# Output chunks of the second attention computed from high and low parts, for two of four head groups

### What is the reference?

```python
q, k, v = jnp.split(x @ w_in, [D_MODEL, D_MODEL + kvw], axis=-1)
...
logits = jnp.where(valid[None, :, None, None, None, :], logits + bias, NEG_INF)
probs = jax.nn.softmax(jnp.concatenate([logits, sink], axis=-1), axis=-1)[..., :-1]
o = jnp.einsum('bnkgij,bnjkd->bnikgd', probs.astype(vb.dtype), vb).reshape(B, S, D_MODEL)
return o @ w_out
...
x = layer_norm(alpha * x + h, ln_mix_g[i], ln_mix_b[i])
x = layer_norm(alpha * x + sq_relu_mlp(x, mlp_w1[i], mlp_w2[i]), ln_ffn_g[i], ln_ffn_b[i])
```

### What does the change do?

The chunks 4 to 7 of `swa_o` (head groups 2 and 3) are split into high and low parts and used by `w_form`. ScalarE writes the heads of these groups as a high part, and VectorE subtracts it from the bank for a low part (`heads_lo`). The splits are put into the lists of the two engines: on ScalarE chunks 4 and 5 ahead of the exponentials of group 0, chunk 6 ahead of `heads_out(0)`, chunk 7 ahead of `heads_out(2)`. Of the up chunks three (0 to 2) are now split ahead of the norm, chunk 3 and 4 inside it, where it was five on ScalarE and four on VectorE.

```diff
--- before.py
+++ after.py
@@ -74,6 +74,7 @@
 MASK_MORE = 4
 PROBS = 3
 FIRST_O, OPEN_O, FIRST = 4, 3, 4
+OUT_RAW = 2
 RAW_FIRST, RAW_OUT, RAW_LATE = 8, 3, 3
 TOK = WIN // 2
 LAST_DOWN = (0, 2, 1, 3)
@@ -93,7 +94,9 @@
 
     if chunk[0] == "w_o":
         return chunk[1] < 2 * FIRST_O
-    return chunk[0] in ("ple_w0", "gate0", "ple_w1", "swa_kv", "swa_o", "gate1") or (chunk[0] == "up0" and chunk[1] < FIRST)
+    if chunk[0] == "swa_o":
+        return chunk[1] < 2 * OUT_RAW
+    return chunk[0] in ("ple_w0", "gate0", "ple_w1", "swa_kv", "gate1") or (chunk[0] == "up0" and chunk[1] < FIRST)
 
 
 EARLY = 6
@@ -363,7 +366,9 @@
         raw_more = [window_room(f"raw_window{i}", i * CHW, [P, CHW]) for i in range(KT * 2 * WIN // CHW)]
         residual_room = region(KT * WIN)
         xres = residual_room("xres", 0, [P, KT, WIN])
-        lo_half = fixed("lo_half", [P, LO_SLOTS, WIN])
+        half_room = region(LO_SLOTS * WIN)
+        lo_half = half_room("lo_half", 0, [P, LO_SLOTS, WIN])
+        ot_low = half_room("ot_low", 0, [P, GROUPS - OUT_RAW, 2, OWN], F32R)
         mask_room = region(max(MASK_SLOTS * 2 * WIN + DV_T * WIN, 2 * CHW))
         masks = mask_room("masks", 0, [P, MASK_SLOTS, 2, WIN])
         sums_last = mask_room("sums_last", 0, [P, 2, WIN])
@@ -433,6 +438,7 @@
         gate1 = wide("gate1", 11 * D, [P, D])
         xg = wide("xg", 12 * D, [P, KT, WIN + 2])
         ot = wide("ot", 12 * D, [P, KT, OWN])
+        ot_high = wide("ot_high", 12 * D, [P, 2, GROUPS, OWN], F32R)
         acc = wide("acc", 14 * D, [P, D])
         pp1 = wide("pp1", 15 * D, [P, D])
 
@@ -503,8 +509,8 @@
         relu_done = sem("relu_done")
         g_sig, g_out = sem("g_sig"), sem("g_out")
         v_turned, q_out, qw_done = sem("v_turned"), sem("q_out"), sem("qw_done")
-        max_done, exp_done, scale_done, pt_done, ot_done = (
-            sem(n) for n in ("max_done", "exp_done", "scale_done", "pt_done", "ot_done"))
+        max_done, exp_done, scale_done, pt_done, ot_done, ot_lo = (
+            sem(n) for n in ("max_done", "exp_done", "scale_done", "pt_done", "ot_done", "ot_lo"))
         acc_set, mv_done, sd_done, x_normed, xt_hi, xt_lo = (
             sem(n) for n in ("acc_set", "mv_done", "sd_done", "x_normed", "xt_hi", "xt_lo"))
         hsq_done, ht_hi, ht_lo, gate_done, out_done, pp_done = (
@@ -1132,9 +1138,14 @@
             def swa_out(g, c, between=None):
 
                 pe.wait_ge(ot_done, g + 1)
-                mm = w_direct(outs[c], lambda kv: ot[:, kv * GROUPS + g, :], g == GROUPS - 1, between=between)
-                if g == GROUPS - 1:
-                    mm.then_inc(bank_full[outs[c]], 1)
+                if g >= OUT_RAW:
+                    mm = w_form(outs[c], 1, lambda kv: (ot_high[:, kv, g, :], ot_low[:, g - OUT_RAW, kv, :]), begin=False,
+                                end=g == GROUPS - 1, told=g == OUT_RAW and c == 0,
+                                lo_ready=lambda kv: pe.wait_ge(ot_lo, g - OUT_RAW + 1))
+                    if g == GROUPS - 1:
+                        mm.then_inc(bank_full[outs[c]], 1)
+                    return
+                mm = w_direct(outs[c], lambda kv: ot[:, kv * GROUPS + g, :], False, between=between)
 
             b = bank(("swa_q", 0))
             w_form(b, 4, query_left).then_inc(bank_full[b], 1)
@@ -1200,7 +1211,7 @@
             keep_busy(("x2_turn", 0), 10, idt)
             turn_x("x2_turn", 0, 0)
             b = bank(("up1", 0))
-            w_form(b, 4, xt_ready, told=True, lo_ready=xt_lo_ready,
+            w_form(b, 4, xt_ready, lo_ready=xt_lo_ready,
                    after={2 * c: lambda c=c: turn_x("x2_turn", 0, 1 + c) for c in range(3)}).then_inc(bank_full[b], 1)
             downs = [bank(("down1", c)) for c in range(2)]
 
@@ -1544,6 +1555,10 @@
 
             def heads_out(g):
                 job = ("heads", g)
+                if g >= OUT_RAW:
+                    act.activation(ot_high[:, :, g, :], ps[:, full(act, job), 0:2 * OWN].rearrange("p (kv s) -> p kv s", kv=2),
+                                   ACT.Copy).then_inc(ot_done, 1)
+                    return
                 act.activation(ot[:].rearrange("p (kv g) s -> p kv g s", kv=2)[:, :, g, :],
                                ps[:, full(act, job), 0:2 * OWN].rearrange("p (kv s) -> p kv s", kv=2), ACT.Copy).then_inc(ot_done, 1)
                 act.wait_ge(ot_done, g + 1)
@@ -1554,9 +1569,11 @@
             query(0)
             split(NTH["swa_q", 7])
             warm(ACT.Exp)
+            split(NTH["swa_o", 2 * OUT_RAW + 1])
             exps(0)
             query(1)
             turned_probs(0)
+            split(NTH["swa_o", 2 * OUT_RAW + 2])
             heads_out(0)
             exps(1)
             exps(2)
@@ -1564,12 +1581,12 @@
             heads_out(1)
             exps(3)
             turned_probs(2)
-            split(first_up)
+            split(NTH["swa_o", 2 * OUT_RAW + 3])
             heads_out(2)
             turned_probs(3)
-            split(first_up + 1)
+            split(first_up)
             heads_out(3)
-            split(first_up + 3)
+            split(first_up + 2)
 
             def root(n):
                 act.wait_ge(mv_done, n + 1)
@@ -1585,9 +1602,11 @@
                         act.sem_inc(free((name, c)), 1)
 
             warm(ACT.Sqrt)
+            root(0)
+            split(first_up + 3)
+            turned("x2_turn", [0])
             split(first_up + 4)
-            root(0)
-            turned("x2_turn", range(QUARTERS))
+            turned("x2_turn", range(1, QUARTERS))
             split(first_up + 5)
             for j in range(UPS + 1):
                 if j > 0:
@@ -2122,6 +2141,7 @@
                 biased(g)
                 maxima(g)
             scaled_probs(0)
+            split(NTH["swa_o", 2 * OUT_RAW])
             queries_out(1)
             biased(2)
             maxima(2)
@@ -2129,8 +2149,24 @@
             biased(3)
             scaled_probs(2)
             maxima(3)
+            split(NTH["swa_o", 2 * OUT_RAW + 1])
             scaled_probs(3)
-            split(first_up + 2)
+            split(NTH["swa_o", 2 * OUT_RAW + 2])
+
+            def heads_lo(g):
+                job = ("heads", g)
+                b = full(dv, job)
+                dv.wait_ge(ot_done, g + 1)
+                dv.tensor_tensor(ot_low[:, g - OUT_RAW, :, :], ps[:, b, 0:2 * OWN].rearrange("p (kv s) -> p kv s", kv=2),
+                                 ot_high[:, :, g, :].bitcast(F32), ALU.subtract).then_inc(ot_lo, 1)
+                dv.wait_ge(ot_lo, g - OUT_RAW + 1)
+                dv.sem_inc(free(job), 1)
+
+            heads_lo(2)
+            split(NTH["swa_o", 2 * OUT_RAW + 3])
+            split(first_up)
+            heads_lo(3)
+            split(first_up + 1)
 
             def token_norm(n, jobs, name):
 
```

### What does the profiler show before the change?

One profiled execution on the slowest core, in us unless ns is written; L12 is line 12 of the kernel. 1 busy time (PEld: TensorE's weight loads), 2 busy tenths in 40 slices (PEclk: granted clock), 3 DMA queues, 4 the chain that ended last, 5 costly groups with the idle time before them and its releaser, 6 DMA issues.

```text
span 654.5 us, 10085 instructions; the slowest of 8 cores (652.9 to 654.5 us)
## 1 busy us (share of the span) xinstructions
PE 648.8 (99%) x3792; PEld 587.9 (90%) x3792; DVE 459.8 (70%) x702; ACT 333.6 (51%) x535; POOL 60.8 (9%) x76
## 2 busy tenths in 40 slices
PE   9999999999999999999999999999999999999998
PEld 7888888999999999999999999999998657888864
DVE  4584452877628886787788887666287768999882
ACT  4432221466525544445377665555156567687742
POOL 0068461600000000000200000000000000000000
PEclk9999999999999999999999999999999999999999
DMA  8957426478721934799698576877298989999970
GB/s 258 309 164 230 101 96 112 124 204 228 230 83 55 287 128 129 219 285 263 157 303 279 181 234 197 259 227 227 79 295 263 326 296 308 335 329 322 335 258 32
DMA packets 40496, 143.19 MB, mean 219 GB/s; under 512 B 4800, under 2 KB 5616, under 8 KB 40448
## 3 DMA queue, kind: packets, MB, share of 16 engines
q1 hardware_dynamic: 38160, 135.55, 66.6%
q0 software_dynamic: 2288, 7.00, 4.6%
HBM read 141.22 MB, written 1.31 MB: 218 GB/s over the span
## 4 chain that ended last, share of the span: by engine, by line
PE 98%; DVE 1%; ACT 0%; issue 0%; DVEq 0%; ACTq 0%
PE ps L795 26%; PE ps L799 12%; PE ps L770 9%; PE ps L812 5%; PE ps L818 5%; PE ps L815 5%; PE ps L960 3%; PE ps L964 3%; PE ps L963 3%; PE ps L827 3%; PE ps L941 3%; PE ps L912 3%; PE ps L917 3%; PE ps L916 3%; PE ps L899 1%; PE ps L895 1%
## 5 line engine op out<-in xcount | busy, mean ns | idle before, releaser
L1283 ACT ACTIVATE wh<-raw 128x1024 fp32r<-128x1024 f32 x108 | 113.2, 1054 | 91.8 <-PE ps L795 59.5
L1654 DVE TENSOR_TENSOR wl<-raw,wh 128x1024 fp32r<-128x1024 f32 x108 | 134.5, 1257 | 28.9 <-ACT wh L1283 28.2
L795 PE MATMUL ps<-xw,wh 128*128 128x384 f32 x384 | 111.0, 361 | 0.0
L799 PE MATMUL ps<-xw,wl 128*128 128x192 f32 x384 | 96.4, 251 | 0.0
L799 PEld LDWEIGHTS ps<-xw,wl 128*128 128x128 f32 x384 | 73.3, 191 | 0.2
L795 PEld LDWEIGHTS ps<-xw,wh 128*128 128x128 f32 x384 | 72.1, 188 | 0.2
L795 PE MATMUL ps<-h,wh 128*128 128x384 f32 x208 | 60.1, 361 | 0.0
L799 PE MATMUL ps<-h,wl 128*128 128x192 f32 x208 | 52.5, 252 | 0.0
L799 PEld LDWEIGHTS ps<-h,wl 128*128 128x128 f32 x208 | 39.7, 191 | 0.0
L795 PEld LDWEIGHTS ps<-h,wh 128*128 128x128 f32 x208 | 39.0, 188 | 0.0
L912 PE MATMUL ps<-xs,wh 128*128 128x512 f32 x80 | 31.8, 397 | 0.0
(11 more groups left out here) (376 smaller groups left out, 1625.0 us busy)
## 6 DMA issues: line engine op xcount, KB each, us to landing
raw<-in_down SPq DMA_DIRECT2D x40, 512.0 KB, 5.4
raw<-in_up SPq DMA_DIRECT2D x31, 512.0 KB, 6.5
raw<-in_w_g SPq DMA_DIRECT2D x16, 512.0 KB, 4.4
raw<-in_x_tok SPq DMA_DIRECT2D x16, 512.0 KB, 5.7
raw<-in_w_v SPq DMA_DIRECT2D x16, 512.0 KB, 4.2
raw<-in_w_q SPq DMA_DIRECT2D x8, 512.0 KB, 9.9
raw_late<-in_up SPq DMA_DIRECT2D x8, 512.0 KB, 9.0
raw<-in_w_o SPq DMA_DIRECT2D x7, 512.0 KB, 10.5
```

Of the source, the lines that this page charges most:

```text
L795: first = pe.matmul(ps[:, b, 0:2 * WIN], wh[s][:, w], x, start=k == 0, stop=False)
L799: mm = pe.matmul(ps[:, b, WIN:2 * WIN], wl[s][:, w], x[:, 0], start=False, stop=k == chunks * KT - 1)
L1283: act.activation(wh[slot][:], raw[r][:], ACT.Copy).then_inc(raw_hi, 1)
L1654: dv.tensor_tensor(lo, src, hi.bitcast(F32), ALU.subtract).then_inc(raw_lo, 1)
```

### How fast was the old version?

| | before |
|---|---|
| median of 3 runs | 656.03 us (656.02 to 733.55) |
| the profiled execution's own time | 656.28 us |
| its span on the slowest core | 654.5 us (652.9 to 654.5 over the cores) |
| PE busy | 648.8 us (99%) |
| DVE busy | 459.8 us (70%) |
| ACT busy | 333.6 us (51%) |
| DMA, mean over the span | 219 GB/s |
| granted TensorE clock, all cores | 1.0 |

### What was predicted before the run?

TensorE was taken to bound the kernel. Terms +3.6 + 0.2 - 1.6 + 0.4 summed to +2.6 us, taken as +2.2 since the landing may come earlier: 658.2 us, range 655.2 to 660.2.

### Faster or slower?

Run time stayed within half a per cent, up by 0.39%.

The changed kernel takes 658.55 us (median, 657.2 to 659.59), the kernel before 655.95 us. The ratio is 1.0039, its 95% interval 1.0029 to 1.005: 2.6 us slower. The profiled execution of the changed kernel took 658.03 us, its span is 656.2 us on core 6, the slowest.

A forecast was written before the change was run, and what follows sets the result against it.

The forecast's parts named there:

- The stall: Before the exponentials of group 0: ScalarE waits for chunk 5 to land, they start 3.6 us later, and TensorE idles about as long.
- The gain of products on high and low parts: Output chunks of groups 2 and 3 on TensorE: eight products at 0.20 us less each, 1.6 us saved.
- The split of output chunk 6 between the turned probabilities and the heads: On ScalarE, between the probabilities and the heads: the split of chunk 6 costs some 0.2 us more.
- VectorE's row of statistics, split and statistics: At the end, VectorE has no gap and TensorE's last chunk gets shorter than the split: perhaps 0.4 us of gain unseen.
- the two splits inside it: Two up-chunk splits left in the gaps of the norm, which they fit: 0 to 0.3 us.
- The strongest way to the other side: Chunk 5 lands before 510 us in most executions, no stall; the 1.6 us gain less 0.4 gives 654.8 us.

### Why was the prediction right, and which of its terms were not?

**Main cause.** The changed kernel is 2.6 us slower (658.55 against 655.95 us) because ScalarE works in order and the split of output chunk 5 was put ahead of the first exponentials, where its data has often not landed. On the slowest core of the profiled execution the chunk landed at 511.2 us, the exponentials started at 512.2 instead of 509.4 us, and TensorE came to the first turned probabilities 2.5 us late. With only the transfers of chunks 4 and 5 moved to the front and every engine's work kept, TensorE's wait was gone on all cores, and on a chip with six cores at the full clock the slowest of the six fell from 656.0 to 653.35 us, below the 653.9 us of the kernel before. There, with nothing added to the kernel before but a wait of ScalarE for output chunk 7 ahead of the first exponentials, the slowest of the six rose to 660.0 us. So the place of the wait makes the loss, not the added work. The Trainium skill, "Trainium Architecture — The Big Picture", section "Inside one NeuronCore", says that each engine has its own instruction stream and meets the others only through semaphores; the trace agrees: exponentials whose maxima were ready waited behind a copy that had nothing to do with them.

**Step by step.**

- *The stall: ScalarE, and TensorE with it, stands until output chunk 5 has landed, 3.6 us expected.* The mechanism held. The size was off: 2.5 us on the slowest core. The landing had been put at 512.8 us from a transfer issued at 500.57 us plus 12.2 us. The execution measured later issued it at 499.21 us, 12.0 us before its landing, while the rest of the stage had moved forward by only 0.93 us. That made the exponentials 2.8 us late. The last 0.3 us lie at VectorE: before the change it scaled the probabilities 0.3 us after the exponentials had ended (512.10 to 512.40 us), as it still worked on the maxima of the next group. In the changed kernel it scaled them at once, so TensorE was 2.5 us late and not 2.8.
- *One core stood for all.* The prediction read the landing on one core. It differs by core and execution: on core 2 the copy of chunk 5 began at 507.8 us, on core 6 at 511.3 us, and TensorE's wait there was none and 2.3 us. On six cores of another chip the median core changed by only +0.3 us (653.4 to 653.7) but the slowest by +2.1 us (653.9 to 656.0). The metric is the slowest of eight, so nearly the whole of a bad landing is paid in each execution, and the range ought to have been argued from that.
- *A term that was missing: the clock.* After the rest of 3.4 us between starts on TensorE (0.9 before) the granted clock was 0.50 and then 0.65 in the next windows of 2 us, and the stretch to the second turn took 7.16 instead of 6.07 us: 1.1 us more. A core that rested 2.9 us kept 1.00 and took 6.1 us. The Trainium skill, "TensorE: Matmul & The Clock Gate", Part 1 ("The HAM clock gate"), has an idle state at 1.2 GHz and a busy state at 2.4 GHz; the 0.50 measured here is the lower one. The prediction put this term at nothing, and the stall 1.1 us too long, and the two errors cancelled. That is luck, and so in part is the nearness of the sum: +2.6 us worked out, +2.2 us forecast, +2.6 us measured. The other seven cores of the profiled execution kept 1.00, but in each of the eight executions the slowest core had a mean clock below it (0.995 to 0.999; 0.997 in the profiled one). Whether small products put on TensorE during the rest would win the 1.1 us back stays open: they were tried on a chip where there was no rest to fill.
- *The gain of products on high and low parts, 1.6 us expected.* 1.25 us on TensorE. The 0.90 us for a plain product came from the busy time of twelve records, which includes the overlapping end of the last; by starts (5.26 us to the next instruction) it is 0.88 us. A product on parts costs 0.23 us a matmul in a run, but the first after a turn took 0.33 us to the next start.
- *The split of output chunk 6 between the turned probabilities and the heads, 0.2 us expected.* Nothing: on a core without a wait the stretch between the first two turns took 6.06 us, and 6.05 us before.
- *The norm: 0.4 us for VectorE's row of statistics, split and statistics, 0 to 0.3 us for the two splits inside it.* 0.33 us together. As before, the first statistics, the split of 1.21 us and the second statistics follow each other without a gap, while TensorE's last chunk got shorter, as had been said. How the 0.33 us divide between the two terms isn't shown.
- *The strongest way to the other side* (chunk 5 lands in time, 654.8 us) is what the transfers of chunks 4 and 5 first brought about: 655.10 us in the one execution in which all eight cores kept the clock. The unaltered change shows it too on a core that didn't wait: in the profiled execution core 2 ended at 652.1 us, 1.1 us below its 653.2 us before. By the two least slowed cores of a chip with a lower clock it was also 1.1 us faster; one of the two had no wait, the other one of 0.76 us.

### What carries over to other kernels?

A split or copy moved ahead of something critical on an in-order engine needs two checks: does its time fit the idle gap, and has its input landed by then, on every core. Here the 2.1 us of copies fitted a gap of 2.6 us; the landing did not. Where all cores must finish, take the landing from the slowest core of several executions; and where the early place is wanted, move the transfer forward along with it.

### What was not expected of the hardware?

- The same transfer, at the same place of the program, let its copy begin at 507.8 us on one core and 511.3 us on another of the same execution, though issued only 1.4 us apart (497.85 and 499.21 us).
- A slightly longer rest on TensorE cost clearly more: 2.9 us between starts cost itself only, 3.4 us cost another 1.1 us by a granted clock of 0.50. With one wait for a later chunk in the kernel before, 3.4 us between starts again cost 1.1 us more (7.17 us to the second turn), and after 4.4 us the windows show 0.76 and 0.50. In that execution four other cores then stood at 0.81 to the end and ended at 676.7 to 678.6 us, where two that didn't had 657.4 and 658.8; whether the rest set that off stays open.
- Whether the change is a loss seems to depend on the clock granted ahead of the stage. In one execution, on two cores with 0.84 to 0.86 between 480 and 500 us and 1.00 in the stage, TensorE came to the residual products 2 to 3 us later (514.4 and 514.7 us), the landing was covered on one and cost 0.76 us on the other, and their spans are 663.1 us before and 662.0 us after (medians, without one execution in which their mean clock was 0.94). A lower clock much earlier didn't help: on another chip a core at 0.81 from about 11 to 160 us and at 1.00 from 175 us on, ahead of the stage too, had TensorE wait 1.0 us.
